# The gate/up products as one wide and one narrow matmul, and sixteen modulation blocks moved behind the down stage

### What does this kernel compute?

```python
mod = jnp.dot(c_act, ada_w[l]) + ada_b[l]            # layer 1: 6 vectors of 1024
...
h = modulate(rms_norm(x, norm2_g[l]), sh2, sc2)
f = jax.nn.silu(h @ w_gate) * (h @ w_up)             # gate/up: 1024 -> 2 x 2816
x = x + g2 * (f @ w_down)                            # down
# layer 2
mod = (c_act @ w_ada[l] + b_ada[l]).reshape(Bsz, N_MOD, D_MODEL)
h = modulate_2(rmsnorm(x, norm_mix[l]), shift_m, scale_m)
proj = h @ w_in[l]                                   # pool | z | xBC | dt
y_ssd = ssd_mixer(...)
x = x + gate_m * (jnp.concatenate([y_pool, y_ssd], -1) @ w_out[l])
h = modulate_2(rmsnorm(x, norm_ffn[l]), shift_f, scale_f)
x = x + gate_f * peer(h, ...)                        # query, product keys, 128 x 128 experts
```

### What does the change do?

The 42 gate/up units behind the first two become joint units. DVE adds the halves of a gate unit into `fT` (`add_gate`) before ACT applies Silu there; ACT copies the second half of an up unit to a buffer, and DVE adds the first half to it and multiplies with the gate (`joint_up`). Of the second layer's modulation blocks, numbers 24 to 39 leave the gate/up and down stages: 24 to 31 are summed by DVE between the convolutions and behind them, 32 to 34 behind the last `ssd_out`, and 35 to 39 behind the scaling of x, ahead of the second residual; bias and gains that need them follow there. Their loads go beside the second layer's projection weights `win2` and beside the first eight units of `wout2`. In the diff, "..." marks lines left out.

```diff
@@ -37,6 +37,7 @@
 LATE = 64
 EARLY = LATE - 16
 WOUT_JOINT = KC - 2
+ADA_BESIDE_XBC = (6, 8, 10, 12, 13, 14, 15)
 MAGIC = 12582912.0
 TWO_PI = (6.28125, 0.0019350051879882812, 3.0199157663446432e-07)
 PI_BELOW = 3.1415925
@@ -212,6 +213,7 @@
         xT = at_place("xT", X_AT, KC * T)[:, :].rearrange("p (k t) -> p k t", t=T)
         mT = at_place("mT", M_AT, KC * T)[:, :].rearrange("p (k t) -> p k t", t=T)
         spare = at_place("spare", M_AT, 2048)
+        up_second, up_sum = [spare[:, at:at + 2 * T].rearrange("p (k t) -> p k t", t=T) for at in (0, 2 * T)]
         h_both = at_place("h_both", H_AT, 2 * KC * T, F32R)[:, :].rearrange("p (z n) -> p z n", z=2)
         h_hi, h_lo = [h_both[:, z, :].rearrange("p (k t) -> p k t", t=T) for z in range(2)]
         arena = at_place("arena", ARENA, 32768)
@@ -503,24 +505,25 @@
                     load(gateup[i * 8 + (j + 4)])
                     if j % 2 == 1:
                         load_ada(ada2[i * 4 + j // 2])
-                    if j % 4 == 3:
-                        load_ada(ada2[i * 2 + (j // 4 + 20)])
             stream(lambda u: down[u], 8, lambda u: ada[u + 40])
-            stream(lambda u: down[u + 8], 8, lambda u: ada2[u + 30])
-            for j in range(6):
-                load(down[16 + j])
-                if j < 2:
-                    load_ada(ada2[38 + j])
+            stream(lambda u: down[u + 8], 4, lambda u: ada2[u + 20])
+            for j in range(10):
+                load(down[12 + j])
             load(dt[0])
-            stream(lambda u: win2[u], XBC)
-            for j in range(NPOOL):
-                load(win2[XBC + KC + j])
+            for j in range(XBC + NPOOL):
+                load(win2[j + (KC if j >= XBC else 0)])
+                if j in ADA_BESIDE_XBC:
+                    load_ada(ada2[adas.n - 48])
 
             sp.wait_ge(d_drained, D_AT["down"] + 4)
             sp.dma_start(pool_wt, pool_w[:, :, :]).then_inc(sem("pool_w_in"), 16)
             sp.dma_start(keysT, keys[:, :, :]).then_inc(sem("keys_in"), 16)
-            stream(lambda u: win2[u + XBC], KC)
-            stream(lambda u: wout2[u], 12)
+            for u in range(KC):
+                load(win2[u + XBC])
+                if u < 8 - len(ADA_BESIDE_XBC):
+                    load_ada(ada2[adas.n - 48])
+            stream(lambda u: wout2[u], 8, lambda u: ada2[u + 32])
+            stream(lambda u: wout2[u + 8], 4)
             for u in range(16):
                 load(query[u])
                 if u % 2 == 1:
@@ -848,19 +851,26 @@
 
             def f_upper(j):
 
-                act.wait_ge(d_drained, j + (D_AT["up"] + 1))
+                act.wait_ge(sem("f_made"), j + 1)
                 nc.scalar.copy(f_hi[:, j, :], fT[:, j, :]).then_inc(sem("f_hi"), 1)
 
-            def gate(j):
+            def joint_gate(j, k):
+
                 split(2)
-                A.free(nc.scalar.activation(fT[:, j, :], A.bank()[:, 0:T], ACT.Silu))
+                A.count.n += 1
+                act.wait_ge(a_drained, A.count.value())
+                nc.scalar.activation(fT[:, j, :], fT[:, j, :], ACT.Silu).then_inc(sem("gate_acts"), 1)
+                act.wait_ge(d_ready, j + (D_AT["up"] + 1))
+                nc.scalar.copy(up_second[:, k % 2, :],
+                               psD[:, (D_AT["up"] + k) % BANKS, T:2 * T]).then_inc(sem("up_second"), 1)
             next_stage()
-            for j in range(2):
-                gate(j)
+            split(2)
+            A.free(nc.scalar.activation(fT[:, 0, :], A.bank()[:, 0:T], ACT.Silu))
+            joint_gate(1, 1)
             f_upper(0)
             with repeat(act, 5, {A.count: 4, halves: 16}) as i:
                 for j in range(4):
-                    gate(i * 4 + (j + 2))
+                    joint_gate(i * 4 + (j + 2), j + 2)
                     f_upper(i * 4 + (j + 1))
             f_upper(FC - 1)
             for at, n, src in ((0, T, mask_st[:, :]), (T, P, mask_st[:, 0:P])):
@@ -1458,33 +1468,49 @@
                 dve.wait_ge(sem("f_hi"), j + 1)
                 lower(f_lo[:, j, :], fT[:, j, :], f_hi[:, j, :], "f_lo")
 
-            def up_chunk(j, behind=True):
+            def first_up():
                 b = Dr.bank()
-                dve.wait_ge(a_drained, j + (A_AT["gate"] + 1))
-                Dr.free(V.tensor_tensor(fT[:, j, :], b[:, 0:T], fT[:, j, :], ALU.mult))
-                if behind:
-                    f_lower(j - 1)
+                dve.wait_ge(a_drained, A_AT["gate"] + 1)
+                Dr.free(V.tensor_tensor(fT[:, 0, :], b[:, 0:T], fT[:, 0, :], ALU.mult), settle=True)
+                dve.sem_inc(sem("f_made"), 1)
+
+            def add_gate(j):
+
+                dve.wait_ge(a_ready, A_AT["gate"] + j + 1)
+                b = psA[:, (A_AT["gate"] + j) % BANKS, :]
+                V.tensor_reduce(fT[:, j, :], b.rearrange("p (z t) -> p t z", z=2), AX.X,
+                                ALU.add).then_inc(a_drained, 1)
+
+            def joint_up(j):
+                b = Dr.bank()
+                dve.wait_ge(sem("up_second"), j)
+                Dr.free(V.tensor_tensor(up_sum[:, j % 2, :], b[:, 0:T], up_second[:, j % 2, :], ALU.add), settle=True)
+                dve.wait_ge(sem("gate_acts"), j)
+                V.tensor_tensor(fT[:, j, :], up_sum[:, j % 2, :], fT[:, j, :], ALU.mult).then_inc(sem("f_made"), 1)
+                f_lower(j - 1)
             dve.wait_ge(sem("c_act"), 1)
             for j in range(FC):
                 lower_weights()
+                if j >= 1:
+                    add_gate(j)
                 if 2 <= j:
                     ada_block(1, j - 2)
                 lower_weights()
-                up_chunk(j, j > 0)
-                if j >= 2 and j % 2 == 1:
-                    ada_block(1, j // 2 + 19)
+                if j == 0:
+                    first_up()
+                else:
+                    joint_up(j)
             f_lower(FC - 1)
             V.tensor_tensor(picks_r, ident[:, 0:SH], ident[:, LOW_ROWS:LOW_ROWS + SH],
                             ALU.add).then_inc(sem("decay_consts"), 1)
             for j in range(20):
-                if j < 18:
-                    ada_block(*((0, j + 40) if j < 8 else (1, j + 22)))
+                if j < 12:
+                    ada_block(*((0, j + 40) if j < 8 else (1, j + 12)))
                 lower_weights()
-            ada_bias(0, 5, 6, "ada_b", 78)
-            ada_bias(1, 0, 5, "ada_b2", 88)
+            ada_bias(0, 5, 6, "ada_b", 68)
+            ada_bias(1, 0, 3, "ada_b2", 72)
             gains(1, 0, 1, "norm_mix")
             own(V.tensor_tensor(scale_cols[:, 0, :], scale_cols[:, 0, :], col("normf", 0, KC), ALU.mult))
-            gains(1, 1, 4, "norm_ffn")
             residual_all(mods[:, 0, 5 * KC:6 * KC])
             norm_modulated("ssq_both", xn2, scale_cols[:, 0, :], mods[:, 1, 0:KC])
             dve.wait_ge(sem("x_roots"), 1)
@@ -1510,6 +1536,7 @@
             V.tensor_tensor_scan(r_u[S, :], inv_row[S, :], r_s[S, :], 0.0, ALU.add,
                                  ALU.add).then_inc(sem("dt_rows"), 1)
             conv_pair(4, xbcT, "conv_w2", 0)
+            ada_block(1, 24)
             conv_pair(6, xbcT, "conv_w2", 0)
             dve.wait_ge(sem("u_upper"), 2)
             low = slice(LOW_ROWS, LOW_ROWS + SH)
@@ -1518,13 +1545,16 @@
                                 u_rows[S, at:at + T - n].bitcast(F32), ALU.subtract).then_inc(sem("u_lower"), 1)
 
             for j in range(8, XBC, 2):
+                ada_block(1, j // 2 + 21)
                 conv_pair(j, xbcT, "conv_w2", 0)
 
             b = Dr.bank()
             V.tensor_scalar(s_cols[:, 0, :, :].rearrange("p t h -> p (t h)"), b[:, 0:2 * SH], -1.0, None, ALU.mult)
             Dr.free(V.tensor_copy(s_cols[:, 1, :, :].rearrange("p t h -> p (t h)"), b[:, 2 * SH:4 * SH]), settle=True)
 
+            ada_block(1, 27)
             for j in range(4):
+                ada_block(1, j + 28)
                 t, side = divmod(j, 2)
                 heads = slice(side * SH // 2, (side + 1) * SH // 2)
                 Dr.free(V.tensor_tensor(
@@ -1588,6 +1618,8 @@
                 if j == 2:
                     lower_mix(NPOOL - 1)
             ssd_out(KC - 1)
+            for j in range(3):
+                ada_block(1, j + 32)
 
             inverse = inverse_root("ssq_ssd")
             for j in range(KC + 1):
@@ -1602,6 +1634,10 @@
             dve.wait_ge(sem("x_normed"), KC)
 
             dve.sem_inc(a_drained, 2)
+            for j in range(5):
+                ada_block(1, j + 35)
+            ada_bias(1, 3, 5, "ada_b2", 88)
+            gains(1, 1, 4, "norm_ffn")
             residual_all(mods[:, 1, 2 * KC:3 * KC])
             norm_modulated("ssq_ffn", xn2, scale_cols[:, 1, :], mods[:, 1, 3 * KC:4 * KC])
 
@@ -1946,7 +1982,7 @@
                         second.then_inc(half_used, 1)
                         R1.full(third)
 
-            def columns(R, n, rhs, second=None, ends=True, ready=None):
```

(9 more changed lines are left out.)

### What does the profiler show before the change?

How to read it: one execution, slowest core, us unless ns; L and a number is a source line. 1 busy time by engine, 2 the same in 40 slices (tenths; PEclk the granted TensorE clock), 3 DMA queues, 4 the chain that set the end, 5 groups by cost and what they waited for, 6 DMA issues and landing times.

```text
span 1389.5 us, 31104 instructions
## 1 busy us (share of the span) xinstructions
PE 1367.4 (98%) x9696; PEld 1265.0 (91%) x9696; DVE 991.5 (71%) x2208; ACT 884.1 (64%) x1847; POOL 651.3 (47%) x503
## 2 busy tenths in 40 slices
PE   8999999999999999999999999999999999999998
PEld 5799999999999988889999999999998888888886
DVE  7778868888877586549990068888876666666665
ACT  5668765555445656437888677777765555555554
POOL 4896782000005867698888887777730000000000
PEclk9999999999999999999999999999999999999998
DMA  9766575988983643565555554444455666566552
GB/s 346 280 242 228 198 257 186 325 321 315 343 311 109 219 137 106 185 227 167 184 183 183 186 169 152 156 160 151 152 167 196 195 189 192 194 196 191 189 194 91
DMA packets 79798, 283.84 MB, mean 204 GB/s; under 512 B 8821, under 2 KB 8949, under 8 KB 79610
## 3 DMA queue, kind: packets, MB, share of 16 engines
q1 hardware_dynamic: 79738, 283.07, 59.4%
HBM read 281.99 MB, written 1.05 MB: 204 GB/s over the span
## 4 chain that ended last, share of the span: by engine, by line
PE 84%; POOL 6%; issue 5%; DVE 2%; ACT 2%; POOLq 0%; DMA 0%; SPq 0%; DVEq 0%
PE psA L1835 20%; PE psA L1838 19%; PE psA L1839 19%; POOL w_lo L564 6%; PE psD L1835 5%; PE psD L1838 5%; PE psD L1839 5%; PE psA L1885 2%; PE psD L2326 1%; PE psD L2327 1%; PE psA L1888 1%; PE psD L1885 1%; PE psD L2283 1%; PE psA L1869 0%; ACT w_hi L629 0%
## 5 line engine op out<-in xcount | busy, mean ns | idle before, releaser
L629 ACT CAST w_hi<-raw 128x512 fp32r<-128x512 f32 x864 | 529.6, 620 | 427.2 <-PE psA L1835 283.2
L564 POOL TENSOR_TENSOR w_lo<-raw,w_hi 128x512 fp32r<-128x512 f32 x476 | 630.5, 1344 | 357.0 <-ACT w_hi L629 346.6
L1835 PE MATMUL psA<-h_both,w_hi 128*128 128x256 f32 x1456 | 420.2, 289 | 0.6 <-POOL w_lo L564 0.5
L1838 PE MATMUL psA<-h_both,w_hi 128*128 128x256 f32 x1456 | 411.4, 283 | 0.0
L1839 PE MATMUL psA<-h_both,w_lo 128*128 128x256 f32 x1456 | 411.3, 282 | 0.0
L1099 DVE TENSOR_TENSOR w_lo<-raw,w_hi 128x512 fp32r<-128x512 f32 x388 | 266.1, 691 | 153.9 <-ACT w_hi L629 152.6
L1835 PEld LDWEIGHTS psA<-h_both,w_hi 128*128 128x128 f32 x1456 | 278.6, 191 | 4.3 <-issue 1.5
L1838 PEld LDWEIGHTS psA<-h_both,w_hi 128*128 128x128 f32 x1456 | 278.8, 191 | 0.1
L1839 PEld LDWEIGHTS psA<-h_both,w_lo 128*128 128x128 f32 x1456 | 278.5, 191 | 0.0
L1835 PE MATMUL psA<-w_hi,u_hi 128*128 128x512 f32 x512 | 199.4, 389 | 0.4 <-DVE u_lo L1162 0.4
L1839 PE MATMUL psA<-w_hi,u_lo 128*128 128x512 f32 x512 | 199.2, 389 | 0.0
(11 more groups left out here) (410 smaller groups left out, 2311.8 us busy)
## 6 DMA issues: line engine op xcount, KB each, us to landing
raw<-expert_down SPq DMA_DIRECT2D x128, 512.0 KB, 3.2
raw<-expert_up SPq DMA_DIRECT2D x128, 512.0 KB, 3.5
arena<-ada SPq DMA_DIRECT2D x96, 512.0 KB, 5.4
raw<-gateup SPq DMA_DIRECT2D x44, 512.0 KB, 5.2
raw<-feat SPq DMA_DIRECT2D x28, 512.0 KB, 4.0
raw<-win SPq DMA_DIRECT2D x24, 512.0 KB, 3.3
raw<-down SPq DMA_DIRECT2D x22, 512.0 KB, 6.4
raw<-wout SPq DMA_DIRECT2D x20, 512.0 KB, 3.2
```

Source lines behind the costliest of these rows:

```text
L564: nc.gpsimd.tensor_tensor(w_lo[:, s * HALF:(s + 1) * HALF], raw_half(n), w_hi[:, s * HALF:(s + 1) * HALF].bitcast(F32), ALU.subtract).then ...
L629: nc.scalar.copy(w_hi[:, n % SLOTS * HALF:(n % SLOTS + 1) * HALF], raw_half(n)).then_inc(hi_ready, 1)
L1835: first = mm(o, w[0], m[0], start=start, stop=False, skip_group_check=True)
L1838: mm(o, w[0], m[1], start=False, stop=False, skip_group_check=True)
```

### How fast was the old version?

| | |
|---|---|
| time, median of 3 | 1388.73 us (1387.63 to 1390.31) |
| the profiled execution, its time and its span | 1391.28 us, span 1389.5 us |
| PE busy over the span | 98% |
| DVE, ACT, POOL busy over the span | 71%, 64%, 47% |
| HBM read | 281.99 MB, 204 GB/s |
| chain that ended last | PE 84%, POOL 6%, issue 5%, DVE 2%, ACT 2% |
| issue to landing, weight unit of `wout` | 3.2 us (median of 20) |
| issue to landing, modulation block | 5.4 us (median of 96) |
| mean granted TensorE clock | 0.995 |

### What happened to the run time?

Change in run time: +1.0%.

The changed kernel takes 1403.26 us (median of 4, 1401.04 to 1404.54), the kernel before 1388.23 us beside it: 1.0105 times as long, 95% interval 1.0094 to 1.0117. It is 15.0 us slower. The profiled execution of after took 1404.54 us, with a span of 1402.7 us; it was the slowest of its four.

What follows compares the result with a forecast made beforehand. PE was taken to bound the kernel where the change acts: 1388.7 us, minus 1.7 for the joint units, plus 6 for the held queue and 1.5 for the clock, gave 1394.5 us, range 1388.5 to 1399.

Steps and rivals of the forecast that it cites:

- The held queue: Wout2 stage: block 39's load waits for block 35's use, holding the ninth wout2 unit's load; PE starts 6 us late.
- The clock behind the gap: After PE's gap in the wout2 stage the clock may fall; 1.5 us added as an estimate.
- The five blocks themselves fit in the 10.70 us that DVE idles: Behind the scaling of x, blocks 35 to 39 fit in DVE's idle time, so their sums add no time.
- The gain of the joint units: Gate/up: a unit takes 2.83 us instead of 2.87, so 42 units give back some 1.7 us; nothing ends earlier in down.
- DVE in gate/up: Gate/up: DVE has an estimated 5.4 us of work in 5.65 for a pair of units, off the path.
- the way above its range: Gate/up: DVE falling behind would put the time above 1399 us; no separate chance given.
- The strongest way to the other side: Wout2 stage: ninth unit's load not held, only joint units count: 1387.0 us, or 1385.5; faster by over 0.2% had chance 0.10.

### Why was the prediction right in its direction and wrong in its size?

The forecast was slower, 1394.5 us with a range of 1388.5 to 1399. It is slower, by 15.0 us and not by 6.

**The main cause.** Two costs of the sixteen modulation blocks that moved behind the down stage, each about 10 us when it acts alone, 16.8 us together, against a gain of 2.1 us. One is the single loading queue: the load of block 39 waits in it for DVE, and the ninth wout2 unit stands behind it. The other is that DVE's sum over a modulation block and GpSimd's work (the subtraction of weights, the additions of squares) slow each other. With the sixteen sums cut to 16 of 1024 products and block 39 loaded behind the wout2 weights, the kernel took 1386.42 us; with the sums cut but the load order of the change, 1396.89; with the sums whole and block 39 late, 1396.83; with both as in the change, 1403.26.

**The held queue: right in mechanism, nearly right in its wait.** The prediction had the ninth unit's load issued at 552.4 and PE 6 us late for it. It was issued at 554.75 and PE waited 6.69 us. The way there was as read: a load in program order waits for the use of a block that DVE reaches only behind the scaling of x. With its clock loss the forecast gave the hold 7.5 us. With the sums cut short, the hold made the wout2 stage 8.0 us longer in the traces, and the kernel 10.5 us longer by medians; the last 2.5 us are not explained.

**The clock behind the gap: right in kind, small in size.** I added 1.5 us. PE worked at half clock from 561.85 to about 566.8, which costs 2.5 us. It had already done so from 536.2 for some 3.2 us (1.6 us), behind a gap that I hadn't foreseen. That first loss is not certain to come: with block 39 loaded late the same gap left the clock at 1.00.

**"The five blocks themselves fit in the 10.70 us that DVE idles": the step that failed.** I priced a block at 1.22 us, its length where GpSimd is idle as the block begins, and asked only whether DVE had the time. For the eleven other blocks, in the projections and beside the sum of squares, the sum had no term at all. What stood at nothing cost 10.4 us by medians with block 39 loaded late, and 9.2 us in the traces: 3.0 in the projections up to the first SSD scores, 2.7 up to the root of the squares, 3.5 in the wout2 stage. The price stood in the trace of the kernel before, in a line that I didn't use, of a block beside GpSimd's subtractions:

```profile
579.78 2.28 DVE L1086 SCALAR_TENSOR_TENSOR arena<-arena 128x1024 f32<-128x1024 f32 x1
```

In the projections and in the wout2 stage GpSimd makes the `w_lo` that PE waits for, and where a block stands beside it the two engines take turns: a block takes up to 2.3 us and not 1.2, a subtraction up to 2.3 us and not 1.3. The blocks fit in DVE's idle time and take it from GpSimd. In the change that shows twice. In the stretch 437 to 490 the subtractions went from 1346 to 1593 ns on average, and the lead of 4.0 us over the kernel before shrank to 1.0 by the first SSD scores. At the sum of squares, three blocks stretched GpSimd's additions of 1.3 us to 1.9, PE waited 2.22 and 0.57 us and the lead of 1.0 us became a lag of 1.7; the 1.6 us at half clock come behind that. In the wout2 stage it is hidden as long as the hold is there, and comes out when the hold is taken away: twelve subtractions in 20.14 us where they had taken 15.56.

The Trainium skill has this, in "SBUF — State Buffer", section "Who interferes with whom": a DVE instruction with two inputs in SBUF contends with a GpSimd instruction that reads SBUF, and one of them blocks until the other is done. The multiply-and-sum of a block has both factors in SBUF. The trace agrees in the main: one of each took 2.2 us, against 1.2 and 1.3 alone, so they ran nearly, though not wholly, one after the other. By the same section it is the second to issue that waits; here the recorded length of both grew.

**The gain of the joint units: too small, for a reason that is partly open.** I forecast 1.7 us, all in gate/up. The gate/up stage took 125.7 us and not 127.9 from its first matmul to the first of down: 2.2 us, as a plain unit took 2.88 us (I had read 2.87 from a window that lacks some records) and a joint one 2.83. The down stage, whose work for PE is the same, took 61.6 us and not 63.1. With the blocks moved and all units plain it took 63.1, so this doesn't come from the blocks that left it; no run shows where it comes from. Even the first figure isn't firm: in two other kernels with the same joint units the gate/up stage took 123.5 us. By medians, the joint units are worth 2.8 us beside the moved blocks (1406.09 and 1403.26).

**DVE in gate/up: right.** I counted 5.4 us of work in 5.65 for a pair of units. DVE was busy 37.78 of 40 us, 5.3 in 5.65, and PE didn't wait. With the blocks left in that stage DVE was busy 39.76 of 40, a pair took 5.86 us, and the kernel with joint units alone took 1391.24 us, 1.0015 times before. The change as designed was sound on that point, and DVE falling behind in gate/up, which the forecast named as the way above its range, did not happen.

**The strongest way to the other side**, 1387.0 us if the load of the ninth wout2 unit isn't held, would not have come true by that alone: without the hold the kernel still took 1396.83. It needed the contention gone as well; then it was 1386.42.

### What carries over to other kernels?

Idle time of one engine is free only for an operation that takes nothing from an engine on the path: before moving vector work, look at what GpSimd does in that stretch, and take the price from a row where both run (here 2.28 us and not 1.22). In a queue that loads in program order, put a load that waits for a late consumer behind every load that an earlier stage needs, however early its place looks free. And measure two suspected costs in a square of four runs: here each alone cost 10 us, both together 17, so undoing either one looked like 6.4 us of gain. Then compare stage by stage: three stages, where nothing that bears on them differed, agreed within 0.1 us between traces, and so showed costs of 3.0 and 2.7 us, where the runs of one kernel spread over 3.5 to 5.7 us.

### What did the hardware show that I had not expected?

- A DVE multiply-and-sum of 128x1024 took 1.22 us with GpSimd idle and 2.3 us beside its subtractions or additions; a subtraction of 128x512 on GpSimd went from 1.3 to up to 2.3 us beside it. Short DVE operations (16 elements) in the same places left GpSimd at 1372 ns on average, against 1346 before.
- Waits alike to 0.02 us didn't always have the same effect on TensorE's clock. Behind waits of 2.2 and 0.57 us with two matmuls between them its granted clock was half for 3.2 to 3.4 us in two profiled executions (the change, and the moved blocks with plain gate/up units) and stayed at 1.00 in a third (block 39 loaded late). One wait of 3.44 us also left it at 1.00. Behind each of the three waits of 6.0 to 6.7 us it was half; waits of 0.4 to 0.6 us, every 2 us, left it at 1.00.
- The pace of the same matmuls differs between builds. The down stage took 63.1 us in both builds with plain gate/up units and 61.5 to 61.7 us in five of the six with joint units (64.9 in the sixth, where DVE was the limit); the joint stage took 125.6 or 125.7 us in three profiled executions and 123.5 in two whose kernels differ from them only behind it, in the place of loads and blocks and the length of sums. One of the two is the run of 1396.83 us, so up to 2 us of what it gained on the change may lie there and not in the queue. No run here shows why.
